# One decoder layer on eight cores: the orders of all engines planned anew, and most low parts of weights taken on VectorE instead of GpSimd

### Which function is being tuned?

```python
def hybrid_mixer(h, w_in, idx_k_g, idx_k_b, attn_norm_g, lower_bound, hgrn_norm_g, w_out):
    proj = jnp.einsum('btd,de->bte', h, w_in)
    aq, ak, av, ag, iq, ik, iw, hq, hf, hi, hg = split_columns(proj)
    o_attn = sparse_attention(aq, ak, av, iq, ik, iw, idx_k_g, idx_k_b)
    o_attn = rms_norm(o_attn, attn_norm_g) * jax.nn.silu(ag)
    o_hgrn = rms_norm(hgrn2(hq, hf, hi, lower_bound), hgrn_norm_g).reshape(B, T, HGRN_WIDTH)
    o_hgrn = o_hgrn * jax.nn.silu(hg)
    mixed = jnp.concatenate([o_attn, o_hgrn], axis=-1)
    return jnp.einsum('bte,ed->btd', mixed, w_out)

def reference(x, meta_tokens, mix_norm, w_in, ...):
    h = jnp.concatenate([meta, x], axis=1)
    h = h + hybrid_mixer(rms_norm(h, mix_norm[0]), w_in[0], ...)
    return rms_norm(h, final_norm)[:, N_META:]
```

### What does the change do?

Only the five plans change. Every operation stays, with its shape. A step `lo` exists on either of two engines, and this choice changes for fifteen chunks: GpSimd takes 7 low parts instead of 22, VectorE 36 instead of 21. The orders of all lists, that of loads and that of projections too, are different. Since buffers are given out by the order of the plans, their reuse changes with them.

```diff
--- before.py
+++ after.py
@@ -105,55 +105,54 @@
 
 
 PE_PLAN = """
-av 1 0, av 0 0, av 2 0, av 1 1, av 0 1, av 2 1, av 1 2, av 0 2, av 3 0, av 1 3, av 0 3, av 3 1-3, av 2 2, av 0 4
-av 1 4, av 3 4, av 2 3-4, av 0 5, av 1 5, av 0 6, av 1 6, av 0 7, ms, av 1 7, av 3 5-6, av 4 0-2, av 3 7, R 0, R 1
-av 2 5, ikw 0-5, hf 0 1 0, ikw 6, hf 0 1 1, ikw 7, hf 0 1 2-3, av 2 6, ikT, av 2 7, av 4 3-5, hf 1 0 0-3, hf 0 0 0-3
-av 4 6-7, hf 0 1 4-5, hf 0 0 4, hf 0 1 6, hf 0 0 5, hf 0 1 7, hf 1 0 4-6, hf 0 0 6-7, hf 1 0 7, iq 0-7, hf 3 1 0-1
-hf 1 1 0, hf 3 1 2-7, qT iq, hf 1 1 1-7, kiT, hf 2 0 0-4, index 0, index 1, hf 2 0 5, index 2, index 3, hf 2 0 6
-hf 3 0 0-7, hf 2 0 7, hf 2 1 0-1, hq 0-7, hf 2 1 2-4, qT hq, hf 2 1 5-7, ak 3 0 0, ak 2 1 0-3, ak 2 0 0, ak 2 1 4-5
-ak 3 0 1-2, ak 2 0 1-2, ak 2 1 6-7, ak 2 0 3-4, ak 3 0 3-5, aq 0-1, ak 3 0 6-7, ak 2 0 5-6, ak 1 1 0-1, ak 0 1 0-5
-ak 2 0 7, ak 0 1 6-7, ak 1 0 0-5, ak 1 1 2, aq 2-4, piece 0, aq 5-7, ak 1 0 6, ak 1 1 3-7, ak 1 0 7, hg 0-1, qT aq
-ak 3 1 0, aT 2, piece 1, ak 0 0 0-3, ak 3 1 1-7, ak 0 0 4-5, piece 2, ak 0 0 6, aT 3, piece 3, aT 0, ak 0 0 7, piece 4
-aT 1, piece 5, piece 6, hg 2-7, G 0, G 1, hi 0, G 2, score 3, hi 1, G 3, score 2, hi 2, G 4, hi 3, G 5, score 1
-hi 4-5, qT hg, G 6, score 0, G 7, probT 0, hi 6, probT 1, hi 7, pv 0, pv 1, probT 2, probT 3, ag 0-1, pv 2, pv 3
-probT_own, mixHT, ag 2-3, pv_own, ag 4-7, o1 0-1, asum, qT ag, o0 0-1, mixAT, o0 2-3, o1 2, o0 4-7, o1 3-7
+av 0 0, av 3 0, av 1 0, av 0 1, av 3 1, av 1 1, av 0 2, av 3 2, av 1 2, av 0 3, av 1 3, av 2 0, av 3 3, av 2 1
+av 0 4-5, av 1 4-5, av 2 2, av 3 4, av 0 6-7, ms, av 1 6, av 2 3, ikw 0-2, R 0, R 1, ikw 3-7, av 1 7, av 4 0, ikT
+av 4 1, av 2 4, av 3 5-6, av 4 2, av 3 7, av 4 3-7, av 2 5-6, hf 1 1 0-1, av 2 7, hf 1 1 2-7, hf 2 0 0-7, hf 1 0 0
+kiT, hf 1 0 1, hf 2 1 0-7, iq 0-3, hf 1 0 2-7, hf 3 1 0-5, iq 4-5, hf 3 1 6-7, hf 3 0 0-4, iq 6-7, hf 3 0 5-7, hq 0-5
+qT iq, hq 6-7, hf 0 0 0-3, qT hq, index 0, index 1, hf 0 0 4-5, index 2, index 3, hf 0 0 6-7, hf 0 1 0, ak 0 1 0-5
+ak 2 0 0-1, hf 0 1 1-7, ak 2 0 2, ak 0 1 6, ak 2 0 3, ak 0 1 7, ak 2 0 4-5, ak 2 1 0-7, ak 2 0 6-7, ak 1 0 0-2
+ak 3 0 0-2, aq 0-1, piece 0, aq 2, ak 3 0 3-7, ak 1 0 3-6, aq 3, ak 1 0 7, ak 0 0 0-2, aT 0, ak 0 0 3-4, aT 1, aT 2
+piece 1, aT 3, piece 2, ak 0 0 5-6, piece 3, ak 0 0 7, aq 4-7, ak 1 1 0-7, piece 4, piece 5, ak 3 1 0-1, qT aq
+piece 6, ak 3 1 2-7, G 0, hg 0-7, G 1, qT hg, hi 0, G 2, hi 1, G 3, score 1, hi 2, G 4, score 3, hi 3, G 5, score 0
+hi 4, G 6, score 2, hi 5-6, G 7, probT 0, probT 1, hi 7, probT 2, probT_own, pv 0, pv 1, ag 0-1, pv 2, probT 3, mixHT
+ag 2-3, pv 3, pv_own, ag 4-7, o1 0-2, asum, qT ag, o0 0-1, mixAT, o0 2-3, o1 3, o0 4-7, o1 4-7
 """
 ACT_PLAN = """
-sq 0, hT 0, high av 0, sq 1, hT 1, high av 1, hT 2, sq 2, high av 2, high av 3, hT 3, sq 3, hT 4, sq 4, high av 4
-hT 7, high av 5, sq 5, hT 5, sq 6, hT 6, high ikw 0, sq 7, high hf 0, out av 0, floor, out av 1, high iq 1, high hf 3
-high hf 1, R 0, R 1, out av 3, high iq 2, ikT, out av 2, high iq 0, high hf 2, high iq 3, out av 4, high hq 0
-high hq 3, high hq 2, out iq, spread 0, high hq 1, qT iq, kiT, spread 1, index 0, index 1, index 2, index 3, summed
-spread 3, high ak 1, high ak 0, high ak 2, out hq, high ak 3, qT hq, high aq 0, spread 2, high aq 3, high aq 1
-out ak 2 1, high aq 2, out ak 3 0, high hg 0, out ak 2 0, out ak 0 1, logs, high hg 1, qexp, out aq, decays
-out ak 1 0, out ak 1 1, high hg 2, qT aq, high hg 3, aT 2, out ak 3 1, kswap 1, aT 3, high ag 0, aT 0, out ak 0 0
-high ag 2, kswap 0, aT 1, aT_own, high ag 3, out hg, high ag 1, ksplit 3, G 0, high o0 0, ksplit 2, G 1, high o0 1
-biases, high o0 3, G 2, score 3, G 3, ksplit 1, score 2, high o1 2, G 4, G 5, ksplit 0, score 1, qT hg, G 6, score 0
-G 7, probT 0, probT 1, hout, probT 2, probT 3, high o1 0, probT_own, mix 1, high o1 3, high o0 2, attn, out ag
-high o1 1, qT ag, mix 0, low 0, low 1, final 0, final 1, final 2, scaled
+sq 0, hT 0, high av 0, hT 1, sq 1, high av 1, high av 2, hT 2, sq 2, hT 3, sq 3, high av 3, high av 4, sq 4, hT 4
+hT 5, sq 5, high av 5, sq 6, hT 6, sq 7, hT 7, high hf 2, high ikw 0, out av 0, floor, R 0, R 1, high hf 3, out av 1
+ikT, high hf 0, high iq 0, high hf 1, out av 3, high hq 0, out av 4, high iq 1, out av 2, high hq 1, kiT, spread 2
+high iq 2, high hq 2, high iq 3, spread 1, out iq, high hq 3, high ak 2, high ak 1, spread 3, qT iq, out hq, high ak 0
+high hg 3, qT hq, index 0, index 1, index 2, index 3, high ak 3, summed, high aq 1, high aq 0, out ak 0 1, spread 0
+high hg 2, out ak 2 1, out ak 2 0, logs, high aq 2, qexp, out ak 3 0, high aq 3, decays, out ak 1 0, aT 0, aT 1, aT 2
+aT 3, out ak 0 0, high hg 1, out aq, high hg 0, out ak 1 1, kswap 0, qT aq, aT_own, out ak 3 1, kswap 1, G 0
+high ag 1, ksplit 1, high ag 0, out hg, high ag 2, G 1, qT hg, high ag 3, G 2, ksplit 3, high o0 0, biases, high o0 1
+G 3, high o0 2, score 1, ksplit 0, ksplit 2, G 4, high o1 2, score 3, G 5, score 0, G 6, score 2, G 7, probT 0
+probT 1, hout, probT_own, probT 2, high o1 0, probT 3, mix 1, high o1 1, high o0 3, attn, out ag, high o1 3, qT ag
+mix 0, low 0, low 1, final 0, final 1, final 2, scaled
 """
 DVE_PLAN = """
-hT 0, lo av 0, sq 1, hT 1, lo av 1, hT 2, sq 2, lo av 2, lo av 3, hT 3, sq 3, hT 4, sq 4, hT 5, sq 5, hT 6, sq 6, hT 7
-sq 7, floor, ms, floor2, lo iq 1, lo hf 1, ikmul, lo iq 0, lo hf 2, ikvar, lo iq 3, mulf 0 1, own av, iktwo, mulf 1 0
-mulf 0 0, lo hq 0, lo hq 3, rope iq, gate 0, mulf 3 1, qT iq, mulf 1 1, kiT, lo hq 2, gate 1, index 0, index 1
-index 2, index 3, mulf 3 0, mulf 2 0, summed, gate 3, lo ak 0, lo ak 1, find 0, qT hq, mulf 2 1, take 0, find 1
-take 1, find 2, take 2, find 3, take 3, find 4, take 4, find 5, take 5, find 6, take 6, find 7, take 7, find 8, gate 2
-lo aq 3, lo hg 0, take 8, sums, piece 0, decays, rope aq, qinf, lo hg 1, gated 0, find 9, take 9, qT aq, piece 1
-find 10, take 10, find 11, take 11, gated 1, find 12, gated 2, piece 2, gated 3, take 12, gated 4, piece 3, gated 5
-find 13, take 13, piece 4, find 14, take 14, piece 5, find 15, piece 6, take 15, krope 3, krope 2, ksplit 3, biases
-ksplit 2, lo ag 0, lo o0 0, score 3, krope 1, score 2, ksplit 1, krope 0, score 1, ksplit 0, qT hg, score 0, hnorm
-lo o1 0, mix 1, mixlow 1, attn, lo o1 3, asum, qT ag, mix 0, mixlow 0, final 0, yrest, final 1, final 2, scaled
+hT 0, lo av 0, hT 1, sq 1, lo av 1, lo av 2, hT 2, sq 2, hT 3, lo av 3, sq 3, lo av 4, sq 4, hT 4, hT 5, sq 5, lo av 5
+sq 6, hT 6, hT 7, sq 7, lo ikw 0, ms, lo hf 2, floor, floor2, ikmul, lo hf 3, ikvar, lo hf 0, lo hf 1, iktwo, lo iq 1
+lo iq 0, mulf 1 1, mulf 2 0, kiT, lo hq 1, own av, mulf 2 1, gate 2, lo iq 2, lo hq 2, mulf 1 0, mulf 3 1, lo iq 3
+gate 1, rope iq, mulf 3 0, lo hq 3, lo ak 1, lo ak 2, qT iq, gate 3, qT hq, index 0, lo ak 0, index 1, mulf 0 0
+index 2, lo hg 3, index 3, lo ak 3, summed, mulf 0 1, find 0, take 0, find 1, gate 0, lo aq 0, take 1, find 2, take 2
+find 3, sums, take 3, decays, qinf, find 4, piece 0, take 4, find 5, take 5, gated 0, lo aq 2, gated 1, find 6
+gated 2, piece 1, gated 3, piece 2, gated 4, take 6, gated 5, piece 3, find 7, take 7, find 8, take 8, find 9, rope aq
+piece 4, take 9, piece 5, lo hg 0, piece 6, qT aq, find 10, take 10, find 11, take 11, find 12, krope 1, take 12
+find 13, take 13, find 14, take 14, find 15, take 15, qT hg, krope 3, ksplit 1, biases, ksplit 3, krope 0, score 1
+krope 2, lo ag 1, ksplit 0, score 3, ksplit 2, lo ag 0, lo ag 3, score 0, lo o0 0, lo o0 1, score 2, lo o0 2, lo o1 2
+hnorm, mix 1, mixlow 1, lo o1 1, attn, lo o0 3, asum, qT ag, mix 0, mixlow 0, lo o1 3, final 0, yrest, final 1, final 2, scaled
 """
 POOL_PLAN = """
-floor, lo av 4, lo av 5, ownT, norm, lo ikw 0, lo hf 0, lo hf 3, rotations, lo iq 2, ikrs, lo hq 1, kzero, lo ak 2
-lo ak 3, lo aq 0, lo aq 1, lo aq 2, lo hg 2, lo hg 3, krope 3, krope 2, lo ag 2, krope 1, krope 0, lo ag 1, lo ag 3
-lo o0 1, lo o0 3, lo o1 2, hnorm, lo o0 2, asum, lo o1 1, final 0, scaled
+floor, ownT, norm, rotations, ikrs, lo hq 0, lo aq 1, kzero, lo hg 2, lo aq 3, lo hg 1, krope 1, krope 0, krope 3
+krope 2, lo ag 2, hnorm, lo o1 0, asum, final 0, scaled
 """
 SP_PLAN = """
-xT 0, gain, w av 0, xT 1, w av 1, xT 2, w av 2, w av 3, xT 3, xT 4, w av 4, xT 7, w av 5, xT 5, xT 6, w ikw 0, tables
-w hf 0, w iq 1, w hf 3, w hf 1, pad, admit, rotations, xk 0, kept, w iq 2, w iq 0, w hf 2, xk 1, w iq 3, w hq 3, xk 2
-w hq 0, w hq 2, xk 3, w hq 1, w ak 0, w ak 2, w ak 1, w ak 3, w aq 0, w aq 3, w aq 1, w aq 2, w hi 0, w hg 0, w hg 1
-w hi 1, w hg 2, w hg 3, w hi 3, w hi 2, w ag 0, w ag 2, w ag 1, w ag 3, w o0 0, w o0 1, w o0 3, xk 4, xk 5, w o1 2
-xk 6, w o1 0, xk 7, w o1 3, residual, w o1 1, w o0 2
+xT 0, gain, w av 0, xT 1, w av 1, w av 2, xT 2, xT 3, w av 3, w av 4, xT 4, xT 5, w av 5, xT 6, xT 7, w hf 2, w ikw 0
+tables, w hf 3, w iq 0, w hf 0, pad, admit, rotations, kept, xk 0, w hf 1, w hq 0, w iq 1, xk 1, w hq 1, w hq 2
```

(3 more changed lines are left out.)

### Where does the old version spend its time?

The page is one execution under the profiler, slowest core; times in us unless marked ns, Lnnn a source line. Parts: engine busy times, 40 slices in busy tenths (PEclk is TensorE's granted clock), DMA queues, the critical chain, the costliest instruction groups (busy, mean ns, idle before and its releaser), DMA issues.

```text
span 193.3 us, 2938 instructions; the slowest of 8 cores (185.7 to 193.3 us)
## 1 busy us (share of the span) xinstructions
PE 168.6 (87%) x1044; PEld 140.5 (73%) x1044; DVE 140.1 (72%) x230; ACT 101.2 (52%) x165; POOL 79.5 (41%) x52
## 2 busy tenths in 40 slices
PE   0499999999999999989999999998079999995940
PEld 0277787689989898989988998766066868874720
DVE  0575864965898998999999999999993410546171
ACT  4578736226376549775178606860444438671051
POOL 4004539932404103899000811999954000237021
PEclk9999999999999999999999999999859999999696
DMA  6799995937959003997139397784101543300002
GB/s 110 244 287 336 327 309 199 246 105 212 259 191 242 39 3 120 237 335 228 59 103 236 99 225 238 220 262 134 56 0 54 203 140 108 114 0 0 0 0 56
DMA packets 10415, 30.63 MB, mean 158 GB/s; under 512 B 1440, under 2 KB 1568, under 8 KB 10400
## 3 DMA queue, kind: packets, MB, share of 16 engines
q1 hardware_dynamic: 10192, 30.04, 52.5%
q10 hardware_dynamic: 208, 0.40, 0.8%
HBM read 29.90 MB, written 0.26 MB: 156 GB/s over the span
## 4 chain that ended last, share of the span: by engine, by line
PE 51%; DVE 26%; issue 10%; POOL 5%; DMA 3%; ACT 2%; SPq 0%; POOLq 0%; DVEq 0%; ACTq 0%
PE psum L1203 10%; PE psum L1209 9%; PE psum L1206 9%; PE psum L1373 5%; PE psum L1267 4%; DVE w_lo L514 4%; PE psum L1281 4%; POOL w_lo L514 3%; DVE work L1050 3%; DVE top L1047 3%; DMA w_raw<-w_first 3%; PE psum L1258 2%; DVE k_lo L1127 2%; PE psum L1411 2%; PE psum L1199 2%
## 5 line engine op out<-in xcount | busy, mean ns | idle before, releaser
L514 POOL TENSOR_TENSOR w_lo<-w_raw,w_hi 128x1024 fp32r<-128x1024 f32 (+1 forms) x22 | 57.7, 2642 | 53.5 <-ACT w_hi L683 53.5
L683 ACT ACTIVATE w_hi<-w_raw 128x1024 fp32r<-128x1024 f32 (+2 forms) x43 | 42.2, 1002 | 18.7 <-PE psum L1281 8.7
L1203 PE MATMUL psum<-hT_hi,w_hi 128*128 128x264 f32 (+1 forms) x136 | 40.3, 297 | 0.6 <-DVE f L931 0.5
L1209 PE MATMUL psum<-hT_hi,w_lo 128*128 128x264 f32 (+1 forms) x136 | 39.8, 293 | 0.1
L1206 PE MATMUL psum<-hT_lo,w_hi 128*128 128x264 f32 (+1 forms) x136 | 39.5, 290 | 0.0
L514 DVE TENSOR_TENSOR w_lo<-w_raw,w_hi 128x1024 fp32r<-128x1024 f32 (+1 forms) x21 | 31.7, 1538 | 8.6 <-ACT w_hi L683 8.6
L1203 PEld LDWEIGHTS psum<-hT_hi,w_hi 128*128 128x128 f32 (+1 forms) x136 | 25.2, 185 | 2.2 <-DVE f L931 0.7
L1209 PEld LDWEIGHTS psum<-hT_hi,w_lo 128*128 128x128 f32 (+1 forms) x136 | 25.2, 185 | 1.1 <-DVE w_lo L514 0.3
L1206 PEld LDWEIGHTS psum<-hT_lo,w_hi 128*128 128x128 f32 (+1 forms) x136 | 25.2, 185 | 1.0
L1373 PE MATMUL psum<-aT,xk 128*128 128x256 f32 (+2 forms) x80 | 21.4, 406 | 0.0
L1203 PE MATMUL psum<-w_hi,hT_hi 128*128 128x512 f32 (+1 forms) x32 | 13.9, 434 | 7.7 <-ACT w_hi L683 7.7
(11 more groups left out here) (193 smaller groups left out, 288.9 us busy)
## 6 DMA issues: line engine op xcount, KB each, us to landing
w_raw<-w_chunks SPq DMA_DIRECT2D x42, 512.0 KB, 5.9
xk<-tokens_k SPq DMA_DIRECT2D x8, 320.0 KB, 5.4
xT<-tokens_t SPq DMA_DIRECT2D x8, 264.0 KB, 8.5
w_raw<-w_first SPq DMA_DIRECT2D x4, 256.0 KB, 6.7
w_raw<-w_ik SPq DMA_DIRECT2D x1, 288.0 KB, 10.9
consts<-t_consts SPq DMA_DIRECT2D x1, 278.5 KB, 11.2
kcos<-t_kcos SPq DMA_DIRECT2D x1, 264.0 KB, 13.7
ksin<-t_ksin SPq DMA_DIRECT2D x1, 264.0 KB, 14.2
```

What stands on the lines that cost most here:

```text
L514: return eng.tensor_tensor(low_part(c), raw(c), high_part(c).bitcast(F32), ALU.subtract)
L683: act.activation(high_part(c), raw(c), ACT.Copy).then_inc(whi.sem, 1)
L1203: pe.matmul(dst, a_hi, m_hi, start=first, stop=False)
L1209: return pe.matmul(dst, a_lo, m_hi, start=False, stop=last)
```

### What were the times without the change?

| what | value |
|---|---|
| time, median of 2 runs | 195.33 us (194.74 to 195.92) |
| the profiled execution: its time / its span | 195.13 us / 193.3 us |
| spans of the eight cores | 185.7 to 193.3 us |
| granted TensorE clock of the slowest core | 0.964 |
| busy: PE / PEld / DVE / ACT / POOL | 168.6 / 140.5 / 140.1 / 101.2 / 79.5 us |

### What did the forecast say?

The prediction took TensorE to set the pace, with the gain coming from holes in its work. Sum: 195.3 - 6 - 1.5 - 2.5 + 3 = 188.3 us; it predicted 188.5 us, 8 in 10 between 183.5 and 195.5.

### Faster or slower?

Change in run time: -4.3%.

The changed kernel takes 186.97 us (median of 11 runs, 185.45 to 188.15) where the kernel before takes 195.72 us (median of 10): 8.75 us less, a ratio of 0.957 with a 95% interval of 0.953 to 0.962.

What follows compares the result with a forecast made beforehand.

Steps and rivals of the forecast that it cites:

- The hole before the first score: TensorE's 6.47 us wait, ended by VectorE's first row maximum; fewer GpSimd low parts and more projection work ahead save 6 us.
- The clock term: Around the wait for the first row maximum, TensorE's granted clock was 0.83; 1.5 us less counted for the clock.
- The hole at the end: fold_rs (2.33 us under a GpSimd low part) and VectorE's 1.75 us wait ended by GpSimd's power: 2.5 us less.
- VectorE's added work: Fifteen more low parts on VectorE, nine ahead of the mask, 11 us; shrinking slow forms (8.2 and 3.6 us) nearly pay.
- New waits for VectorE in the middle: New waits on VectorE in the middle of the kernel, claimed to take back 3 us of the gain.
- The slower ending: VectorE gets little back: mask up to 11 us later, hole grows, about 200 us; slower by over 2% had chance 0.12.

### Why was the prediction right, and where its steps were off?

The forecast was 188.5 us, between 183.5 and 195.5; 186.97 us came. The main cause is that GpSimd's subtractions ran beside VectorE's short operations on two paths for which TensorE waits. With only four low parts taken off GpSimd beside the mask, the kernel fell from 195.62 to 188.49 us; with only two taken off it around the attention's norm, to 192.19 us. Together they gave 184.03 us in one run, less than the whole change.

- **The hole before the first score (6.47 us of TensorE waiting for the first row maximum): right in size.** I counted 6 us for the hole and 1.5 us for the clock behind it, and gave two reasons: GpSimd's low parts leave that stretch, and the new order places more projection work ahead of the score. The first reason is enough by itself: with the old order of TensorE and four low parts moved, the row maximum came at 133.34 us instead of 140.40, the hole closed completely, and the time fell by 7.1 us. A kernel that moved nothing and only let GpSimd wait for the mask took 191.08 us in one run. In the changed kernel the second reason works too. Its mask is no longer stretched, but it is ready at 138.1 us instead of 135.4, and the row maximum starts between 136.6 and 141.1 us on the eight cores, where it started between 135.5 and 140.7 before. On core 3 TensorE does not wait for it because it arrives later: it has 4.1 us more matmuls ahead of the second score, and it has lost 2.6 us more to earlier waits. How the gain divides between the two reasons there was not measured. The clock term holds in its direction: from 141 to 146 us, just behind the hole, the granted clock of core 3 was 0.56 before and 1.00 after; its size by itself was not measured.
- **The hole at the end: right, but sized too small.** I counted 2.5 us; moving the two low parts gave 3.4. I had added up the wait (2.06 us) and a little for GpSimd's power. What I left out is again the clock, which on core 3 was 0.51 from 179.5 to 183 us, behind the hole, and 1.00 with the hole gone: in that stretch seven projection matmuls took 0.63 us each and began about 0.43 us apart, and with the hole gone they took 0.39 to 0.40 us and began 0.23 us apart, 1.4 us less for the seven.
- **VectorE's added work: it paid for itself in full.** I expected 11 us of low parts ahead of the mask, nearly paid back. VectorE has fifteen low parts more and is busy 138.9 us on core 3 instead of 140.1; up to the end of the mask, with nine more of them, it is busy 111.0 us instead of 112.1. Its large low parts fell from a mean of 1.74 to 1.22 us, its four key low parts from 6.1 us in all to 2.8. (In the forecast I took 0.63 us for one of these alone; it takes 0.70, so their excess was 3.3 us and not 3.6.)
- **New waits for VectorE in the middle: 3 us forecast; 3.0 found on VectorE and 0.8 on ScalarE.** On core 3 the changed kernel has waits of 2.0 us on VectorE's product for the gates (0.5 before), 1.5 us on one of its low parts, and 0.5 and 0.3 us on ScalarE, these three not there before: 3.8 us in all. The wait at the start is 0.9 us shorter in return. Set against the two gains measured apart, 195.7 - 7.1 - 3.4 = 185.2 us, the changed kernel's 187.0 us leave 1.8 us for everything else in the change. The old orders with the same fifteen moves have one of 3.0 us and take 187.76 us. The old orders with the six moves have none over 0.5 us and take 184.03 us, in one run.
- **The slower ending (the mask up to 11 us later, the hole larger) did not come,** because VectorE got back what it was given. The mask did come 2.7 us later on core 3, through VectorE's waits and not through its work, and TensorE's added work covered that.

The gain therefore needs the move of low parts to VectorE, and it did not need the new orders. The old orders with fifteen low parts moved (of the nineteen that the change takes from GpSimd; it gives four back) took 187.76 us, within the scatter of the changed kernel's runs, and the new orders with those fifteen back on GpSimd took 198.93 us in one run. That the new orders are worth nothing whatever the split is not shown: the place of the fifteen steps was chosen by hand in both, and the changed kernel leans on its own order at the first score.

The trace of the kernel before tells how the two engines disturb each other. Beside the row of GpSimd low parts, an operation of VectorE that takes 0.41 us alone took 2.58, one of 0.68 took 2.72, and one of 0.70 took 2.86. Each grew by 2.0 to 2.2 us, whatever its own length, and that is nearly one GpSimd low part (2.41 us on average in the changed kernel). This is waiting for a turn and not a lower rate. The turns do not alternate strictly: the last of the four GpSimd low parts of that row, begun at 137.6 us, took 5.1 us, and two large low parts of VectorE beside it took 1.21 us each, not stretched at all.

```profile
L514 POOL TENSOR_TENSOR w_lo<-w_raw,w_hi x4: 2520/2820/5095, 129.6 to 137.6; 128x1024 fp32r<-128x1024 f32 x4
L514 DVE TENSOR_TENSOR w_lo<-w_raw,w_hi x2: 1206/1206/1207, 138.1 to 139.3; 128x1024 fp32r<-128x1024 f32 x2
```

(Shortest, median and longest in ns, then the first and last start in us.) The Trainium skill, page "SBUF — State Buffer", section "Who interferes with whom", says that an operation of VectorE with two inputs in SBUF, or one in a two-port mode, and a GpSimd operation that reads SBUF exclude each other for a whole instruction; by that rule, the trace agrees. It says too that an operation of VectorE with at most one SBUF input outside those modes is not held. The kernel before shows that as well, beside three GpSimd low parts:

```profile
77.58 4.55 DVE L514 TENSOR_TENSOR w_lo<-w_raw,w_hi 128x1024 fp32r<-128x1024 f32 x2
77.98 8.75 POOL L514 TENSOR_TENSOR w_lo<-w_raw,w_hi 128x1024 fp32r<-128x1024 f32 x3 [0.90 <-ACT w_hi L683]
82.05 0.68 DVE L1047 MAX8 top<-work 64x8 f32<-64x512 f32 x1
```

The two low parts of VectorE took 4.55 us instead of 2.4, while the search's MAX8 kept its 0.68. This is why the search, long as it is, did not suffer from GpSimd, and why the harm sat in the few operations right behind it. Two of the harmed operations, the mask's first (0.41 us alone) and fold_rs (0.26), have one tensor input and were made to wait all the same. The first is faster than the two-input operation of the same size (0.68), which would fit a two-port mode; no row names the mode, so for these two it stays an inference.

### What carries over to other kernels?

An engine that takes work off a busy one can cost more than it takes: before giving GpSimd an elementwise operation on SBUF, look at what VectorE does in the same microseconds, and keep GpSimd quiet, or only later, where a short VectorE operation releases TensorE. In a trace, look for one operation whose duration jumps by a constant, about one operation of the other engine, beside rows that keep theirs. When a plan is made anew as a whole, try its smallest part alone: here six steps out of some hundreds gave the gain of all, and with the rest of the change in place the kernel took 3 us longer (184.03 us in one run against 186.97).

### What did the runs show that was not expected?

The cost of this overlap hangs on how the two engines happen to meet. In one execution of the kernel before, on core 0, the mask took 1.53 and 1.68 us instead of 2.58 and 2.72 on core 3, the row maximum came at 135.49 us instead of 140.40, and core 0 ended after 185.7 us where core 3 took 193.3. Since the time is that of the slowest of eight cores, one lucky core gains nothing. In the two profiled executions the cores lie within 7.6 us of each other before and within 4.3 us after.

GpSimd's operations were stretched as well: its four low parts beside the mask took 13.15 us, 3.29 each, where the seven left in the changed kernel average 2.41.

A hole can cost more than its length: on core 3 the granted clock was 0.56 for five microseconds behind the one of 6.47 us, and behind the one of 2.06 us seven matmuls took 0.63 us instead of 0.39. Not every hole does. All eight cores of the kernel before waited 2.05 or 2.06 us for fold_rs, but from 178 to 183 us the granted clock was 0.66 on core 3 and 0.71 on core 1 and stayed at 1.00 on cores 2, 4, 5, 6 and 7. What decides this the runs do not show.
